# Gathered expert rows moved into the query gap and into the gate-matrix stage of the first layer

## The chip, the cores and the metric

The program runs on one core of a Trainium2 chip. The metric is the time of one execution in device microseconds, lower is better. The engines are TensorE (PE; PEld loads its weights), VectorE (DVE), ScalarE (ACT), GpSimd (POOL) and SyncE (SP). DMAs are issued from SP's queue and from POOL's; both end on the same 16 DMA engines.

## The reference

Two layers of a transformer block over 256 context and 512 latent tokens of width 1024: mixing (a gated recurrence, windowed attention, neighbourhood attention), then a product-key expert layer. The change is in the expert layer alone:

```python
def block(hb):                                   # 128 tokens
    q = (hb @ wq).reshape(128, 8, 2, 128)        # queries: 8 heads, two halves
    s = jnp.einsum('thpd,hpnd->thpn', q, subkeys)
    top_s, top_i = lax.top_k(s, 16)              # per half
    cand_s = top_s[:, :, 0, :, None] + top_s[:, :, 1, None, :]
    best_s, pos = lax.top_k(cand_s.reshape(128, 8, 256), 16)
    idx = ...                                    # 16384 experts, 8 x 16 = 128 per token
    g = jax.nn.softmax(best_s, axis=-1)
    a = jax.nn.gelu(jnp.einsum('td,thkd->thk', hb, u_tab[idx]))
    return jnp.einsum('thk,thkd->td', g * a, v_tab[idx])
```

## The kernel before

A block is 128 tokens; there are six in the first layer (two of context, four latent) and four in the second. The expert table is read as 128 tiles of 128 experts; a tile has a u half and a v half of 512 KB each.

For all but the last two blocks the activations are made in an *up pass* over two blocks (a pair): tile by tile ("step" c) the u half comes into one of four ring slots, ACT copies it to a reduced-precision high part, DVE subtracts to get the low part (`low_gathered`, L2318, the *split*), PE makes three products (L1187, 24 matmuls), ACT applies gelu, and SP stores the 128 x 256 result to DRAM (`hx`). After a few steps the pair's successor gets its *queries*: eight 1 MB tiles of query weights through the same ring, 16 products on PE (L1146) in four PSUM banks, copied out by ACT, then scores per head. DVE then finds the top 16 (`retrieve`): the lists of the first five heads at once, the rest spread over the later steps. POOL multiplies the index tables for it (`products(0)`, `products(1)`).

What a token needs of its 128 experts is then fetched by indirect DMA from POOL's queue. One *activation gather* (`take_activations`, L640) fetches for one rank k the activation of each of 128 tokens, 4 bytes to a partition. One *row gather* (`take_row`, L646) fetches for rank k the v row of each token, 4 KB to a partition, 512 KB in all. DVE adds a row, scaled by gate times activation, into PSUM (`add_row`, L2290 and L2293, the *row sum*; a block's rows go in order into `total`, PSUM banks 2 and 3). A row needs a buffer, and its buffer is free when the row before it there is summed (semaphore `acc_done`).

In the first layer the second up pass has six row buffers (`vU`) and sums the 128 rows of block 0 beside its products, spread evenly over the steps after the queries; PE's queries themselves use banks 0 to 3, so no row is summed before they are over. POOL issues, in order: 32 activations of block 0, two more after each of the 16 query products, then for each of the 128 rows the row and one activation, 64 of block 0 and then `FEW` = 64 of block 1.

Then follows the *gate-matrix stage* (`gbuild`), which builds the gates of the last two blocks for all 16384 experts: 64 groups of four tokens. DVE writes one-hots (L2397, four buffers), ACT weighs them (L1607) and copies the product out (L1612), PE multiplies (L1231). POOL gathers 64 more activations of block 1 meanwhile. The dense stage (`gemm`) sends the last two blocks through all 128 experts of every tile: PE does the up product (L1252, 16 instructions) and the down product (L1261, 8) of each tile, 1 MB to a tile, loaded four ahead. Beside it POOL fetches and DVE sums the rows of blocks 1, 2 and 3: 384 rows in nine buffers and the 256 activations that are left. `row_plan` sets at which step each row is summed (`due`) and in which buffer it lies; DVE waits for each row in its program order, with the product of the gates (L2437) between them. Every stage ends when all of PE, ACT, DVE and POOL have reached its end (`end`).

The second layer has one up pass, sums no rows in it and is not changed: all new paths hang on `beside_products`, which is empty there.

## Time and profile before

| | |
|---|---|
| time, median of 3 runs | 5311.69 us (5302.96, 5311.69, 5311.86) |
| profiled execution | 5303.05 us, its span 5301.4 us |
| busy share of the span | PE 90%, DVE 60%, POOL 37%, ACT 30% |
| moved | 1103 MB, 208 GB/s over the span |
| gathers | 768 of activations (L640), 768 of rows (L646) |

All positions below are microseconds from the first instruction of the profiled execution. Of the first layer, the second up pass lies at about 1480 to 2014, the gate-matrix stage at 2019 to 2130, the dense stage at 2130 to 3084. Busy shares are averages over stages that have different limits, so a stage is read by itself: which engine never rests in it, and who waits for whom.

### The profile page before, as it was taken

Reading aid. Unit: us, or ns where it says so; the run is one execution under the profiler, and the core shown is the slowest. Engines: PE = TensorE matmul, PEld = TensorE weight load, DVE = VectorE, ACT = ScalarE, POOL = GpSimd, SP = SyncE. Lnnn points to the kernel's source line nnn. Section 1 sums busy time; section 2 is a strip of 40 time slices with the busy share of each in tenths; the row PEclk is TensorE's granted clock in tenths of the full one; section 3 lists DMA queues with packets and bytes.
Section 4 is the critical chain, followed back from the end, with each engine's and each line's share of the span. In section 5 each row is a group of like instructions: output and inputs, shape, how many; then the busy total and the mean of one; then the engine's idle time right before and its main releaser. Section 6 shows DMA issues by size and latency. Waiting matters only on the chain.

```text
span 5301.4 us, 76501 instructions
## 1 busy us (share of the span) xinstructions
PE 4760.7 (90%) x25470; PEld 3885.5 (73%) x25470; DVE 3169.2 (60%) x6165; ACT 1580.3 (30%) x3001; POOL 1963.0 (37%) x1948
## 2 busy tenths in 40 slices
PE   8888888999988886999998987789899987999998
PEld 4557677898988885665565655568798986888886
DVE  1563363767558977256565725616375756677777
ACT  1220241353433438100000012314235348232232
POOL 1110121000048876377777511103000007576652
PEclk9888999999999999999999997799999999999999
DMA  3221112464658992599999932111255561899997
GB/s 150 88 95 49 43 33 105 149 218 156 200 166 299 350 367 88 206 374 374 376 372 379 406 140 80 65 55 43 110 172 191 176 190 48 304 370 349 352 373 266
DMA packets 316677, 1103.39 MB, mean 208 GB/s; under 512 B 59392, under 2 KB 108672, under 8 KB 267872
## 3 DMA queue, kind: packets, MB, share of 16 engines
q1 hardware_dynamic: 165024, 648.09, 34.6%
q0 software_dynamic: 151488, 453.35, 23.1%
q8 instruction: 72, 1.18, 0.1%
q14 instruction: 93, 0.76, 0.0%
HBM read 1037.13 MB, written 62.03 MB: 207 GB/s over the span
## 4 chain that ended last, share of the span: by engine, by line
PE 60%; POOL 12%; DVE 10%; issue 8%; DMA 6%; ACT 2%; POOLq 1%; DVEq 0%; ACTq 0%; PEldq 0%; SPq 0%
PE PS L1187 14%; PE PS L1252 12%; PE PS L1276 7%; POOL arena L640 6%; PE PS L1146 5%; DMA arena<-in_experts,arena 5%; PE PS L875 4%; POOL arena L646 4%; PE PS L878 4%; PE PS L1261 3%; PE PS L1108 3%; DVE PS L2293 2%; PE PS L940 1%; PE PS L919 1%; PE PS L997 1%
## 5 line engine op out<-in xcount | busy, mean ns | idle before, releaser
L1187 PE MATMUL PS<-hS,wS 128*128 128x256 f32 x9216 | 1169.8, 291 | 110.7 <-DVE wS L2318 77.5
L1187 PEld LDWEIGHTS PS<-hS,wS 128*128 128x128 f32 x9216 | 1155.0, 199 | 124.8 <-DVE wS L2318 87.4
L2293 DVE SCALAR_TENSOR_TENSOR PS<-arena,PS 128x1024 f32<-128x1024 f32 x762 | 979.7, 1286 | 345.0 <-DMA arena<-in_experts,arena 323.3
L640 POOL DMA_INDIRECT arena<-hx,arena x768 | 849.3, 1106 | 397.4 <-issue 229.5
L646 POOL DMA_INDIRECT arena<-in_experts,arena x768 | 770.5, 1003 | 515.4 <-DVE PS L2293 293.9
L1252 PE MATMUL PS<-hS,ring 128*128 128x256 f32 x4096 | 928.4, 380 | 3.1 <-POOLq L382 3.1
L1252 PEld LDWEIGHTS PS<-hS,ring 128*128 128x128 f32 x4096 | 779.5, 190 | 167.1 <-issue 60.3
L2318 DVE TENSOR_TENSOR wS<-ring,wS 128x1024 fp32r<-128x1024 f32 x384 | 474.2, 1236 | 326.4 <-ACT wS L1545 325.5
L1261 PE MATMUL PS<-ring,arena 128*128 128x512 f32 x1024 | 471.5, 604 | 48.6 <-DVE arena L2437 48.5
L1651 ACT ACTIVATE arena<-PS 128x256 f32<-128x256 f32 x256 | 98.3, 384 | 1192.3 <-PE PS L1252 1185.9
L1545 ACT ACTIVATE wS<-ring 128x1024 fp32r<-128x1024 f32 x384 | 403.7, 1053 | 9.2 <-DMA ring<-in_experts 5.2
L1276 PE MATMUL PS<-wS,gS_ 128*128 128x512 f32 x1536 | 396.9, 407 | 0.0
L1261 PEld LDWEIGHTS PS<-ring,arena 128*128 128x128 f32 x1024 | 193.6, 192 | 258.0 <-issue 188.9
L1553 ACT ACTIVATE arena<-PS 128x256 f32<-128x256 f32 x384 | 147.2, 383 | 681.7 <-PE PS L1187 681.5
L631 POOL TENSOR_TENSOR arena<-arena 128x1024 f32<-128x1024 f32 x30 | 78.2, 2634 | 727.2 <-DVE arena L1901 727.2
L1146 PE MATMUL PS<-arena,ring 128*128 128x256 f32 x1280 | 295.7, 386 | 46.0 <-DMA arena<-in_subk 32.1
L1276 PEld LDWEIGHTS PS<-wS,gS_ 128*128 128x128 f32 x1536 | 289.0, 188 | 60.8
L1146 PEld LDWEIGHTS PS<-arena,ring 128*128 128x128 f32 x1280 | 240.9, 193 | 90.1 <-issue 59.4
L563 POOL TENSOR_TENSOR arena<-arena 128x384 f32<-128x384 f32 (+1 forms) x48 | 37.9, 790 | 608.1 <-DVE arena L2075 512.4
L878 PE MATMUL PS<-ring,arena 128*128 128x256 f32 x1088 | 245.8, 388 | 12.3 <-DVE arena L834 9.2
L878 PEld LDWEIGHTS PS<-ring,arena 128*128 128x128 f32 x1088 | 210.9, 195 | 46.8 <-DVE arena L834 10.0
L875 PE MATMUL PS<-arena,ring 128*128 128x384 f32 (+1 forms) x688 | 235.0, 503 | 6.7 <-PE PS L875 2.4
(302 smaller groups left out, 5399.5 us busy)
## 6 DMA issues: line engine op xcount, KB each, us to landing
ring<-in_experts SPq DMA_DIRECT2D x256, 1024.0 KB
ring<-in_experts SPq DMA_DIRECT2D x384, 512.0 KB
ring<-in_wcat SPq DMA_DIRECT2D x80, 1024.0 KB
hx<-arena SPq DMA_DIRECT2D x384, 128.0 KB
ring<-in_wq SPq DMA_DIRECT2D x40, 1024.0 KB
arena<-in_rpb POOLq DMA_DIRECT2D x96, 128.0 KB, 2.6
arena<-hx,arena POOLq DMA_INDIRECT x768, 6.3
arena<-in_experts,arena POOLq DMA_INDIRECT x768, 7.7
```

The source lines that it names most:

```text
L640: pool.indirect_dma_start(out=aX[n][:, k:k + 1], out_offset=None, in_=src, in_offset=bass.IndirectOffsetOnAxis(ap=at[:, k:k + 1], axis=0)) ...
L646: pool.indirect_dma_start(out=dst, out_offset=None, in_=d["experts"].rearrange("l c p (h f) -> (l c p h) f", h=2), in_offset=bass.Indirect ...
L875: mm = pe.matmul(bank[n % 4][:, 0:end_ - at], w[:, k, m * P:(m + 1) * P], hT[:, k, at:end_], start=(k == 0), stop=(k == KD - 1))
L878: mm = pe.matmul(bank[n % 4][:, 0:TW], hT[:, k, part * P:(part + 1) * P], w[:, k, :], start=(k == 0), stop=(k == KD - 1))
L1146: mm = pe.matmul(bank[n % 4][:, 0:PASS], w[:, m, k, :], hP[:, k, :], start=(k == 0), stop=(k == KD - 1))
L1187: mm = pe.matmul(bank[6 + c % 2][:, 0:PASS], u[:, k, :], hS[:, h, k, :], start=(part == 0 and k == 0), stop=(part == 2 and k == KD - 1))
L1252: mm = pe.matmul(bank[c % 2][:, 0:PASS], u[:, k, :], hS[:, 0, k, :].bitcast(F32), start=(k == 0), stop=(k == KD - 1))
L1261: mm = pe.matmul(bank[4 + 2 * tb + h], gel[2 + c % 2][:, tb * P:(tb + 1) * P], ring[:, sl, D + 512 * h:D + 512 * h + 512], start=start, st ...
L1276: mm = pe.matmul(bank[4 + 2 * tb + h], gS_[:, 2 * (c % 2) + g, tb * P:(tb + 1) * P], wS[:, 2 * (c % 2) + v, 512 * h:512 * h + 512], start= ...
L1545: act.activation(wS[:, 2 * (c % 2), :], ring[:, c % SLOTS, 0:D], ACT.Copy).then_inc(s["xu_hi"], 1)
L2293: op = dve.scalar_tensor_tensor(out=total, in0=row, scalar=aX[n][:, k:k + 1], in1=total, op0=ALU.mult, op1=ALU.add)
L2318: dve.tensor_tensor(wS[:, 2 * (c % 2) + 1, :], ring[:, c % SLOTS, 0:D], wS[:, 2 * (c % 2), :].bitcast(F32), ALU.subtract).then_inc(s["slot ...
```

## The change

Rows of block 0 and block 1 are gathered and summed at other times.

1. In the second up pass the first `LEAD` = 12 rows are gathered right after the 32 first activations, through four of the six buffers, and summed by DVE between its last split ahead of the queries and the lists of the retrieval. The queries of this pass use two PSUM banks instead of four, since banks 2 and 3 hold the sum. The other 116 rows are spread over the steps after the queries.
2. In the same pass `FEW` goes from 64 to 88: 24 more activations of block 1. `SECOND_HALF`, the row at which POOL makes `products(1)`, goes from 68 to 76.
3. In the gate-matrix stage POOL gathers 24 rows of block 1, through three halves of ring slots 2 and 3, and the 40 activations of block 1 that are left, in turns. DVE sums the rows between its one-hots, from group 10 to 52; its loop is written out for this. The block's gates come into the fourth half. SP's first loads into slots 2 and 3 for the dense stage wait for the 24 sums.
4. The dense stage plans 360 rows instead of 384.

```diff
+def beside_gates(layer):
+    return 24 if beside_products(layer) else 0
-def row_plan(blocks, free):
-    lead, total = 2, blocks * P
+def row_plan(blocks, free, taken):
+    lead, total = 2, blocks * P - taken
...
-        FEW = 64
-        SECOND_HALF = 68
+        FEW = 88
+        LEAD = 12
+        SECOND_HALF = 76
+        vG = [ring[:, 2, 0:D], ring[:, 2, D:2 * D], ring[:, 3, 0:D]]
+        gG = ring[:, 3, D:D + P]
...
 # SP, stream(..., rows=P + beside_gates(l) if beside_gates(l) else 0)
+                        if rows and sl == 2 and isinstance(i, int):
+                            sp.wait_ge(s["acc_done"], rows)
...
 # POOL, second up pass
+                        for r in range(LEAD):
+                            if r >= 4:
+                                pool.wait_ge(s["acc_done"], rows0 + r - 3)
+                            take_row(vU[r % 4], r % 4, vA[:, 0], r)
                         for n in range(16):
                             if n == 13:
                                 products(0)
                             pool.wait_ge(s["pq_done"], 16 * t["pass"] + n + 1)
                             take_activations(3, f0, range(32 + 2 * n, 34 + 2 * n))
                         pool.wait_ge(s["s_done"], 8 * (t["pass"] + 1))
-                        for r in range(P):
+                        for r in range(LEAD, P):
                             if r == SECOND_HALF:
                                 products(1)
-                            if r >= len(vU):
+                            j = (r - LEAD) % len(vU)
+                            if r >= LEAD + len(vU):
                                 pool.wait_ge(s["acc_done"], rows0 + r - len(vU) + 1)
-                            take_row(vU[r % len(vU)], r % len(vU), vA[:, 0], r)
-                            if r < P - 64:
-                                take_activations(3, f0, [r + 64])
+                            elif j < 4:
+                                pool.wait_ge(s["acc_done"], rows0 + LEAD - 4 + j + 1)
+                            take_row(vU[j], j, vA[:, 0], r)
+                            if r - LEAD < P - 64:
+                                take_activations(3, f0, [r - LEAD + 64])
                             if r >= P - FEW:
                                 take_activations(0, f0 + 1, [r - (P - FEW)])
...
 # POOL, gate-matrix stage
-                take_activations(0, late[0], range(ahead, built))
+                beside = beside_gates(l)
+                if beside:
+                    pool.dma_start(gG, gx[l, late[0]]).then_inc(s["gx_in"], 16)
+                    rows0, taken = t.get("rows", 0), ahead
+                    for r in range(beside):
+                        if r >= len(vG):
+                            pool.wait_ge(s["acc_done"], rows0 + r - len(vG) + 1)
+                        take_row(vG[r % len(vG)], r % len(vG), vA[:, 1], r)
+                        upto = ahead + (r + 1) * (built - ahead) // beside
+                        take_activations(0, late[0], range(taken, upto))
+                        taken = upto
+                    t["rows"] = rows0 + beside
+                else:
+                    take_activations(0, late[0], range(ahead, built))
...
-                order = [(b, k) for b in late for k in range(P)]
+                order = [(b, k) for b in late for k in range(P)][beside:]
...
 # PE and ACT, queries(nq): bank[n % nq], PE waits for the copy of product n - nq
-                    queries()
+                    queries(2 if f > fb else 4)
...
 # DVE, second up pass
+                    if second:
+                        while taken["rows"] < LEAD:
+                            early_row()
                     steps = retrieve(t["pass"], 32 * (q + 1), 4 * gates_at(l, f) + 1)
...
-                        while second and taken["rows"] < min(P, (c - meet - 1) * P // (PK - 4 - meet)):
+                        while second and taken["rows"] < min(P, LEAD + (c - meet - 1) * (P - LEAD) // (PK - 4 - meet)):
                             early_row()
...
 # DVE, gate-matrix stage
                     def one_hots(i, first):
                         for g in range(GD):
+                            while isinstance(i, int) and own["rows"] < min(beside, (GD * i + g - 8) * beside // 44):
+                                row_beside()
...
+                    if beside:
+                        for i in range(1, PASS // (4 * GD)):
+                            one_hots(i, False)
+                    else:
+                        with dve.Fori(1, PASS // (4 * GD)) as i:
+                            one_hots(i, False)
```

`row_beside` sums one row with `add_row(0, None, vG[k % 3], k % 3, k)`; before the first it multiplies the first 32 activations by their gates (`weigh` with `gG`).

## Rows read from the trace of the kernel before

**Rows 1.** Windows: engines' busy us, then clock, DMA share, GB/s.

```profile
1535.00:1551.00 16.00, 15.85 (x92) 14.21 (x91) 0.64 (x1) 2.36 (x6) 4.72 (x5) 1.00 0.58 223
1612.00:2000.00 388.00, 340.31 (x2612) 332.42 (x2611) 328.53 (x453) 150.42 (x222) 310.09 (x259) 0.95 0.98 354
2020.00:2122.00 102.00, 71.62 (x485) 60.52 (x486) 76.98 (x64) 100.56 (x306) 83.11 (x63) 0.97 0.08 29
2400.00:2950.00 550.00, 501.43 (x1688) 319.52 (x1687) 337.57 (x326) 27.03 (x71) 416.57 (x444) 0.98 0.99 376
2950.00:3083.00 133.00, 130.60 (x448) 84.74 (x446) 90.11 (x87) 7.10 (x19) 55.01 (x57) 1.00 0.89 360
```

**Rows 2.** Groups, 1612 to 2000: busy, mean ns, idle before.

```profile
L646 POOL DMA_INDIRECT arena<-in_experts,arena x128 | 153.9, 1202 | 38.9 <-issue 32.2 <-DVE PS L2293 6.7
L640 POOL DMA_INDIRECT arena<-hx,arena x129 | 151.8, 1176 | 39.3 <-issue 39.3
```

**Rows 3.** Waits: total, times, longest; 1612 to 2000, then 2960 to 3070.

```profile
DVE PS L2293 <- DMA arena<-in_experts,arena: 48.5, 45, 3.4
...
POOL arena L646 <- DVE PS L2293: 6.7, 22, 0.3
...
POOL arena L646 <- DVE PS L2293: 44.5, 43, 2.5
```

**Rows 4.** Groups, 2300 to 2950.

```profile
L646 POOL DMA_INDIRECT arena<-in_experts,arena x289 | 272.4, 942 | 89.2 <-issue 77.2 <-DVE PS L2293 12.0
...
L640 POOL DMA_INDIRECT arena<-hx,arena x226 | 215.6, 954 | 69.0 <-issue 69.0
```

**Rows 5.** Timeline of POOL in the second up pass: start, length.

```profile
1526.49 1.33 POOL L640 DMA_INDIRECT arena<-hx,arena  x1 [0.30 <-issue]
1543.00 0.95 POOL L640 DMA_INDIRECT arena<-hx,arena  x1 [15.19 <-PE PS L1146]
...
1595.91 9.30 POOL L631 TENSOR_TENSOR arena<-arena 128x1024 f32<-128x1024 f32 x4
...
1670.54 1.86 POOL L646 DMA_INDIRECT arena<-in_experts,arena  x1 [0.30 <-DVE PS L2293]
```

**Rows 6.** Timeline of DVE in the second up pass.

```profile
1551.18 0.87 DVE L1810 MAX8 arena<-arena 128x8 f32<-128x128 f32 x4 [15.54 <-ACT arena L1511]
...
1559.58 0.87 DVE L1810 MAX8 arena<-arena 128x8 f32<-128x128 f32 x4 [0.63 <-ACT arena L1511]
...
1609.33 2.36 DVE L2318 TENSOR_TENSOR wS<-ring,wS 128x1024 fp32r<-128x1024 f32 x2 [1.55 <-ACT wS L1545]
...
1670.36 1.22 DVE L2318 TENSOR_TENSOR wS<-ring,wS 128x1024 fp32r<-128x1024 f32 x1
```

**Rows 7.** Groups of the gate-matrix stage, 2015 to 2130.

```profile
L640 POOL DMA_INDIRECT arena<-hx,arena x64 | 85.3, 1333 | 31.9 <-issue 19.2 <-POOLq L382 12.7
L2397 DVE TENSOR_TENSOR wS<-iota,arena 128x1024 fp32r<-128x1024 f32 x64 | 78.2, 1225 | 31.3 <-PE PS L1231 25.0 <-POOLq L382 6.3
```

**Rows 8.** DMA issues, median us to landing; 1612 to 2000, then 2020 to 2125.

```profile
arena<-in_experts,arena POOLq DMA_INDIRECT x128, 7.5
...
arena<-hx,arena POOLq DMA_INDIRECT x64, 2.7
```

**Rows 9.** Timeline of DVE near the dense stage's end.

```profile
3064.91 2.68 DVE L2293 SCALAR_TENSOR_TENSOR PS<-arena,PS 128x1024 f32<-128x1024 f32 x2 [1.87 <-DMA arena<-in_experts,arena]
```

**Rows 10.** Timeline of the gate-matrix stage's first and last work.

```profile
2019.05 4.63 DVE L2397 TENSOR_TENSOR wS<-iota,arena 128x1024 fp32r<-128x1024 f32 x4 [6.33 <-POOLq L382]
...
2127.48 0.60 ACT L1612 ACTIVATE arena<-PS 128x512 f32<-128x512 f32 x1 [0.77 <-PE PS L1231]
...
2130.28 0.57 POOL L719 DMA_DIRECT2D arena<-ix  x1 [5.98 <-POOLq L382]
```

**Rows 11.** Timeline of PE in the dense stage, one product twice.

```profile
3059.79 3.60 PE L1261 MATMUL PS<-ring,arena 128*128 128x512 f32 x8
...
3066.68 3.60 PE L1261 MATMUL PS<-ring,arena 128*128 128x512 f32 x8
```

More of the change, by code:

```diff
@@ L404, in _, with stream @@
             tally = {"tiles": 0}
-            def stream(src, count, width=TILE_F, dense=None):
+            def stream(src, count, width=TILE_F, dense=None, rows=0):
                 base = tally["tiles"]
@@ L495, in _ @@
                 sp.dma_start(hS[:, 0].bitcast(F32), hP).then_inc(s["h_in"], 16)
-                stream(d["experts"][l], PK, dense=l)
+                stream(d["experts"][l], PK, dense=l, rows=P + beside_gates(l) if beside_gates(l) else 0)
         @block.gpsimd
@@ L725, in _ @@
                 v_at = {b: (vC if early and b >= f0 + 2 else vA)[:, b % 2] for b in late}
-                due, buf, prev = row_plan(len(late), buffers_free(l))
+                due, buf, prev = row_plan(len(late), buffers_free(l), beside)
                 rest = [(n, k) for n in range(len(late)) for k in range(built if n == 0 else 0, P)]
@@ L1115, in _, with queries @@
                 t["y"] = base + OUT_TILES * (NB - fb)
-                def queries():
+                def queries(nq=4):
                     ps_ = t.get("pass", 0)
@@ L1504, in _, with queries @@
                 t["tiles"] += (FIRST if l == 0 else 0) + LATE[l] + IN_TILES + OUT_TILES
-                def queries():
+                def queries(nq=4):
                     ps_ = t.get("pass", 0)
@@ L1577, in _ @@
                         step_gathered(meet - 1, c, 0, last=(c == SLOTS - 1))
-                    queries()
+                    queries(2 if f > fb else 4)
                     high_gathered(meet, 0, WQ_TILES)
@@ L2271, in indices, with weigh @@
                     dve.tensor_copy(v_to, vF)
-                def weigh(n, q, loads):
+                def weigh(n, q, loads, gates=None):
                     t[f"taken{n}"] = t.get(f"taken{n}", 0) + (q == 0)
@@ L2278, in weigh @@
                     part = slice(32 * q, 32 * q + 32)
-                    link(dve.tensor_tensor(aX[n][:, part], aX[n][:, part], gX[n][:, part], ALU.mult))
+                    link(dve.tensor_tensor(aX[n][:, part], aX[n][:, part], (gX[n] if gates is None else gates)[:, part], ALU.mult))
                 def add_row(n, y, row, j, k):
@@ L2333, in early_row @@
                             weigh(3, k // 32, t["gates"])
-                        add_row(3, yU, vU[k % len(vU)], k % len(vU), k)
+                        j = k % 4 if k < LEAD else (k - LEAD) % len(vU)
+                        add_row(3, yU, vU[j], j, k)
                     if second:
@@ L2388, in _, with row_beside @@
                     gb = ps_ * (PASS // 4)
+                    beside = beside_gates(l)
+                    own = {"rows": 0}
+                    def row_beside():
+                        k = own["rows"]
+                        own["rows"] = k + 1
+                        if k == 0:
+                            t["gates"] = t.get("gates", 0) + 1
+                            weigh(0, 0, t["gates"], gG)
+                        add_row(0, None, vG[k % len(vG)], k % len(vG), k)
                     def one_hots(i, first):
                         for g in range(GD):
+                            while isinstance(i, int) and own["rows"] < min(beside, (GD * i + g - 8) * beside // 44):
+                                row_beside()
                             if not first:
@@ L2401, in _ @@
                     one_hots(0, True)
-                    with dve.Fori(1, PASS // (4 * GD)) as i:
-                        one_hots(i, False)
+                    if beside:
[4 more added lines that the diff above has]
+                            one_hots(i, False)
+                    assert own["rows"] == beside
                     end(f"gbuild{l}{b0}")
@@ L2414, in _ @@
                     late = beside_dense(l)
-                    due, buf, prev = row_plan(len(late), buffers_free(l))
-                    order = [(n, k) for n in range(len(late)) for k in range(P)]
+                    due, buf, prev = row_plan(len(late), buffers_free(l), beside)
+                    order = [(n, k) for n in range(len(late)) for k in range(P)][beside:]
                     r0 = t.get("rows", 0)
```

8 lines of the change are left out of this document (4 added, 4 removed).

## Prediction

> **What bounds the kernel now.** I read the cores line first (one core), then the chain of waits, which names the stages: in the first layer's second up pass, gate-matrix stage and dense stage it runs largely through rows arriving by indirect DMA. The table by stretch [rows 1] shows why one engine's mean says nothing: in the up pass after the queries (1612 to 2000) and in the dense stage (2400 to 2950) the DMA engines are busy 0.98 and 0.99 of the time and PE has gaps, while in the query gap (1535 to 1551) VectorE has 0.64 us of work, and in the gate-matrix stage the transfers are idle (0.08) and ScalarE is full (100.6 of 102 us).
>
> The groups and the waits of the up pass decide between POOL and the transfers. Its 257 gathers cost 1.18 and 1.20 us each and 0.30 us of issue before the next [rows 2], 1.49 us together and 384 of 388 us: POOL never rests. VectorE waits 48.5 us there for rows, while POOL's 22 pauses behind VectorE are never over 0.3 us, which is its usual issue [rows 3]: the six row buffers are not short. So POOL's issue sets the pace there. In the dense stage a gather costs 0.94 + 0.30 = 1.245 us [rows 4], and from 2300 to 2950 POOL's 515 of them fill 641 of 650 us. Only after 2960, with no small gathers left, does POOL truly wait for buffers: 44.5 us in 43 waits of up to 2.5 us [rows 3].
>
> Why 1.49 in one place and 1.245 in the other: a gather that starts while VectorE runs a two-operand instruction on SBUF is held until 0.82 us after its end. The gather of 1670.54 lasts 1.86 us, to 1672.40, and the split beside it ran from 1670.36 to 1671.58 [rows 5, 6]. In the gate-matrix stage every gather is caught (mean 1333 + 300 ns, one per one-hot instruction) [rows 7]. Row sums, which add into PSUM, are all that VectorE does for long in the dense stage, and there nothing is held.
>
> **Part 1, twelve rows ahead of the queries.** POOL is free from 1527.8 to 1543.0 and VectorE from 1535.6 to 1551.2 [rows 5, 6]. Four rows are issued at once. The other eight wait for their buffer: issue, landing, sum. A small gather lands in 2.7 us in a quiet stretch and a row in 7.5 in the busy one [rows 8]; with query weights loading beside it (DMA 0.58) I take 5 us. A sum costs 1.34 us when it follows its own kind [rows 9]. Rows 0 to 3 end at 1541.3, row 4 lands at 1542.6, rows 4 to 7 end at 1548, row 8 lands at 1549.2, row 11 ends at 1554.6, so 3.4 us after the gap. The score lists behind it have waits of 0.6 us to give up [rows 6], and the first split after the queries waits 1.55 us for ScalarE anyway [rows 6]; the POOL products of 1595.91 may move by half a us. Cost 0.5 us; bounds 0 (landing in 4 us) and 4 us (nothing absorbed). POOL's pairs of activations behind the twelve rows start some 6 us late and catch up at 2.5 us a pair against the queries' 4. Query products in two banks instead of four: each waits for a copy made a whole product earlier, so 0; if the copies sat behind the score copies it would be a few tenths for each of fourteen.
>
> **Part 2, the rest of the second up pass.** POOL had 128 rows + 64 activations of this block + 64 of the next = 256 gathers; now 116 + 64 + 88 = 268. Bytes fall by 12 x 0.52 MB, but POOL is the bound: 12 x 1.245 = +14.9 us with the holds going by splits (one a step, as many as before), 12 x 1.49 = +17.9 if they go by gathers. I take +15, since each split catches about one gather. Between rows 40 and 76 there are three gathers to a row, elsewhere two, and a step then takes 4.6 us (1.074 rows x 3 x 1.245 + 0.6 of holds) instead of 3.3; POOL stays full, so the sum does not change, except that the first rows, at 3.3 us a step, come close to VectorE's own work (up to +3). Bounds: +10 (a third of the holds vanish with fewer row sums in the way) and +18. POOL's second products come 64 rows into this stretch instead of 68, ahead of the lookups that need them: 0.
>
> **Part 3, 24 rows in the gate-matrix stage.** POOL's count stays 64: 24 rows for 24 activations (and one gates load, 0.6). What changes is that VectorE now waits, in order, for rows. Row k is due at one-hot 10 + 1.83k; the first at 14.5 us after the stage's first one-hot (4.6 for four, then six at 1.64). POOL puts 1 + 40/24 = 2.67 gathers to a row: 3.32 us if none is held, 4.36 at 1.63 each. VectorE needs 1.83 x 1.13 (back to back, [rows 10]) + 1.34 = 3.4 us a row; ScalarE only 1.83 x 1.64 = 3.0. I take 3.8: of two one-hots in a row only the first can hold a gather, by about 0.5, because the next one starts 0.82 + 0.30 us after the first's end, when the second is done. The first three buffers go at once; row 3 and the activations queued behind it on POOL wait for the first sum (15.9), and row 5 is issued at 24 us, row 23 at 24 + 18 x 3.8 = 92.4; landing 4 us (2.7 + 0.52 MB at about 400 GB/s), sum and one-hot 2.5: 98.9. Twelve groups of ScalarE remain, 19.7, and 1.6 for the last copy: 120.2. Before, the last copy ended at 2128.08, 109.0 after the same start, and the next stage began 2.2 us on [rows 10]. So +11. Bounds: at VectorE's 3.4 us row 23 is summed at about 94 instead of 97.7, so +7; at 4.36 it is +21. SP's queue, with all later dense tiles behind it, waits for the 24 sums; then ring slots 2 and 3 load, 2 MB in some 6 us, under the 19.7: nothing. They would cost 6 us if the twelve groups were not there. The loop written out saves VectorE's branches, off the path.
>
> The Trainium skill (SBUF — State Buffer, Who interferes with whom) lets a two-input VectorE instruction take only the read interface and infers that descriptor writing goes on beside it; by that a gather would cost 1.245 here and this part would be the +7 and the sum -5.5. The held gather above [rows 5, 6] speaks against it.
>
> **Part 4, the dense stage.** 360 rows instead of 384. The program's planner gives 3.19 rows a step in the steady part instead of 3.44; with 256 activations over the first 304 (328) rows that is 5.87 instead of 6.12 gathers, at 1.245 us 7.31 instead of 7.62 us a step, both above PE's 6.89 from one product to the same of the next [rows 11]. POOL finishes the activations 24 x 1.245 = 30 us earlier; at that point VectorE is 0.65 step less far (+4.6), and the last 19 steps have 0.13 MB less each (-2.5). Sum -28. Bounds: -33 (12.6 MB at 376 GB/s, if transfers were the bound) and -20 (holds and late rows keep some).
>
> **Sum.** +0.5 + 15 + 11 - 28 = -1.5 us. The profiled execution took 5303.05 us (span 5301.4), so 5301.5 by its own count. The runs shown lie at 5303 and 5312, median 5311.69; -1.5 from there is **5310 us**, no change. 0.2% is 10.6 us, about what a measurement of this kernel can tell from none.
>
> **Rivals.**
> *Transfers bound the up pass.* For it: DMA 0.98 busy. Against: POOL's full row and no buffer wait. Then 6.3 MB less at 354 GB/s gives -18 instead of +15: -18 + 11 - 28 = -35, 5277. The Trainium skill (SBUF — State Buffer, A bandwidth-pool intuition that's wrong (but worth ruling out)) gives some 358 GB/s of HBM to a core and calls it the usual bound; both stages would sit on it, and the time would be this one. Here the dense stage moves 376 GB/s over 550 us [rows 1], so the figure is no ceiling. Chance 0.14.
> *Small prices all at their low ends:* +10, +7, -31: -14, 5298. For it: row sums hold no gather, and both stages get more of them in POOL's way. Chance 0.16.
> *Slower: the gate-matrix stage is throttled by POOL.* Place: VectorE's wait for rows 6 to 23; price 4.36 us a row, +21, with +18 in the up pass: +12, 5323. It decides once a row takes over 4.3 us there. For it: every gather of that stage is held now. Against: VectorE would be idle part of each row. Chance 0.18.
> *Slower: the three-gather stretch starves PE and the gap does not hide the twelve rows:* +4 + 21 + 13 - 25 = +13, 5325. Chance 0.08.
> *No net change*, the forecast: 0.44. Its own range is 5300 to 5321.
>
> **Chances and range.** Faster by over 0.2%: 0.14 + 0.16 = 0.30; within: 0.44; slower: 0.18 + 0.08 = 0.26. The range runs from 5286, which leaves most of the first rival out, to 5331, the slower cases with some 5 us of run to run.
>
> **What would show it.** Right: the query gap filled with twelve row sums, first list at about 1554; last row of the up pass summed some 15 us later; POOL without pauses there; VectorE waiting for rows in the gate-matrix stage, which ends some 11 us later relative to its start; dense steps of 7.3 us in the middle and that stage 28 us shorter. Wrong: POOL pausing for buffers in the up pass (then transfers or VectorE bound it), no waits for rows in the gate stage, or dense steps that stay at 7.6.

## The result, and the profile after

The changed kernel takes 5323.68 us (median of 8 runs, 5316.04 to 5332.59) against 5304.46 for the kernel before beside it (8 runs, 5298.49 to 5311.86): ratio 1.0034, 95% interval 1.0024 to 1.0044. It is slower by some 18 us. Forecast was no change, with 0.26 for slower. The profiled execution has a span of 5321.3 us against 5301.4.

To see where the 19.9 us lie I cut the first layer at five instructions of the timeline and give the time between them: **A** from the second up pass's first split to the first split after the queries; **B** from there to the end of that pass's last split; **C** to the first one-hot; **D** to the dense stage's first gate product; **E** to the end of its last gate product. The changed kernel and all runs below, one profiled execution each. Outside the five stretches these executions differ by up to 11 us (3706.9 to 3717.8), so what an edit does to a stage is read from its column and not from the ratio alone:

| | A | B | C | D | E | ratio to before |
|---|---|---|---|---|---|---|
| before | 127.9 | 399.0 | 10.7 | 117.9 | 937.8 | |
| after | 135.1 | 411.4 | 16.7 | 134.9 | 915.1 | 1.0034 |
| after - before | +7.2 | +12.4 | +6.0 | +17.0 | -22.7 | sum +19.9 |
| gap rows alone | 135.2 | 389.4 | 14.1 | 115.0 | 939.5 | 0.9992 |
| four gap rows | 126.6 | 394.2 | 10.7 | 116.9 | 939.1 | 0.9985 |
| 24 activations alone | 126.3 | 426.8 | 16.1 | 113.8 | 939.8 | 1.0045 |
| gate rows, no gap rows | 128.1 | 432.3 | 14.6 | 136.1 | 916.2 | 1.0050 |
| gate rows to the end | 137.3 | 409.5 | 14.1 | 125.3 | 914.3 | 1.0016 |
| two query banks alone | 126.5 | 394.7 | 10.7 | 116.5 | 939.2 | 1.0001 |
| one-hots' numbers in PSUM | 136.3 | 409.8 | 14.5 | 118.2 | 915.3 | 1.0012 |
| activations into idle POOL | 127.1 | 400.4 | 10.8 | 116.8 | 936.8 | 1.0005 |
| PSUM, four gap rows | 128.2 | 413.8 | 16.5 | 117.4 | 914.3 | 1.0009 |
| fewer activations (44 + 84), PSUM | 126.3 | 391.0 | 16.0 | 118.1 | 939.9 | 1.0003 |
| half gap rows | 128.5 | 411.4 | 15.6 | 135.4 | 916.3 | 1.0034 |
| combined | 128.2 | 391.0 | 14.3 | 115.7 | 913.9 | 0.9947 |

The windows of the changed kernel that answer to [rows 1]: the query gap with the twelve sums, the up pass after the queries, the gate-matrix stage, the middle of the dense stage. Columns as there.

```profile
1535.00:1563.00 28.00, 27.15 (x144) 23.55 (x143) 15.51 (x14) 4.27 (x10) 12.11 (x13) 1.00 0.92 371
1620.00:2020.00 400.00, 342.64 (x2600) 332.67 (x2599) 313.82 (x437) 150.21 (x222) 316.64 (x272) 0.94 0.92 327
2044.00:2169.00 125.00, 84.31 (x486) 73.85 (x487) 103.90 (x89) 103.88 (x306) 85.05 (x65) 0.81 0.39 119
2450.00:3000.00 550.00, 517.94 (x1764) 333.85 (x1763) 331.64 (x323) 28.43 (x74) 408.82 (x435) 0.98 0.99 377
```

The gap's transfers went from 0.58 to 0.92; the up pass fell from 0.98 to 0.92 with POOL still full; in the gate-matrix stage ScalarE is no longer full (104 of 125 us, as VectorE); the dense stage moves what it moved before, with PE fuller.

The query gap, answering to [rows 5, 6]: VectorE's timeline first, then POOL's products and the first split behind the queries.

```profile
1535.29 1.29 DVE L2321 TENSOR_SCALAR PS<-arena 128x1024 f32<-128x1024 f32 x1
1536.77 1.29 DVE L2324 SCALAR_TENSOR_TENSOR PS<-arena,PS 128x1024 f32<-128x1024 f32 x1 [0.19 <-DMA arena<-in_experts,arena]
1540.55 1.29 DVE L2324 SCALAR_TENSOR_TENSOR PS<-arena,PS 128x1024 f32<-128x1024 f32 x1 [2.49 <-DMA arena<-in_experts,arena]
1544.29 1.29 DVE L2324 SCALAR_TENSOR_TENSOR PS<-arena,PS 128x1024 f32<-128x1024 f32 x1 [2.46 <-DMA arena<-in_experts,arena]
...
1561.91 1.29 DVE L2324 SCALAR_TENSOR_TENSOR PS<-arena,PS 128x1024 f32<-128x1024 f32 x1 [1.21 <-DMA arena<-in_experts,arena]
1563.11 0.87 DVE L1841 MAX8 arena<-arena 128x8 f32<-128x128 f32 x4
```

```profile
1604.48 9.31 POOL L642 TENSOR_TENSOR arena<-arena 128x1024 f32<-128x1024 f32 x4 [9.10 <-DVE arena L1932]
...
1616.28 2.36 DVE L2349 TENSOR_TENSOR wS<-ring,wS 128x1024 fp32r<-128x1024 f32 x2
```

The twelve sums take 27.8 us instead of the 16 that 1.34 each would make, VectorE waits for nearly every row by itself, the first list comes at 1563.1 instead of 1551.2, and POOL's products, which cost no wait before, now wait 9.10 us for VectorE's lists. These are the last of those lists, first in the kernel before, then in the changed one:

```profile
1589.09 4.63 DVE L1901 TENSOR_TENSOR arena<-arena,iota 128x1024 f32<-128x1024 f32 x4
```

```profile
1599.76 4.63 DVE L1932 TENSOR_TENSOR arena<-arena,iota 128x1024 f32<-128x1024 f32 x4
```

They end 10.7 us later. Before, POOL's products began 2.2 us after them (1595.91 against 1593.72), and the first split then waited 1.55 us for ScalarE [rows 5, 6]. These two slacks absorb some 3.7 us, and the other 7 are paid at the first split.

The gate-matrix stage's groups, answering to [rows 7]:

```profile
L2446 DVE TENSOR_TENSOR wS<-iota,arena 128x1024 fp32r<-128x1024 f32 x64 | 76.0, 1221 | 15.9 <-POOLq L390 9.7 <-PE PS L1262 6.2
L651 POOL DMA_INDIRECT arena<-hx,arena x40 | 58.3, 1458 | 12.2 <-issue 12.2
...
L2324 DVE SCALAR_TENSOR_TENSOR PS<-ring,arena,PS 128x1024 f32<-128x1024 f32 x23 | 29.6, 1287 | 14.4 <-DMA ring<-in_experts,arena 14.4
L657 POOL DMA_INDIRECT ring<-in_experts,arena x24 | 26.2, 1090 | 8.1 <-issue 6.4 <-DVE PS L2321 0.9 <-DVE PS L2324 0.8
```

Until its last gather at 2150 POOL pauses 1.7 us in all for buffers, and VectorE waits 14.4 us for rows: POOL sets the rate. The sum of row 5 begins 31.0 us after the first one-hot, that of row 23 at 105.5, so 4.14 us a row; the last copy ends 130.5 us after the start, 109.0 in the kernel before.

### The profile page after: what moved, and what is told of

Same layout as the page of the kernel before. It is cut to its first block, busy times and chain, and to the rows that moved or that the text cites. A ratio compares the mean times of both kernels' runs of the same rounds, so it can differ in the third digit from the quotient of the medians.

```text
span 5321.3 us, 76369 instructions
## 1 busy us (share of the span) xinstructions
PE 4770.7 (90%) x25470; PEld 3901.6 (73%) x25470; DVE 3162.1 (59%) x6165; ACT 1585.2 (30%) x3001; POOL 1954.0 (37%) x1949
## 4 chain that ended last, share of the span: by engine, by line
PE 58%; POOL 12%; DVE 10%; issue 9%; DMA 7%; ACT 3%; POOLq 1%; ACTq 0%; DVEq 0%; PEldq 0%
PE PS L1218 13%; PE PS L1283 12%; POOL arena L651 7%; PE PS L1307 7%; DMA arena<-in_experts,arena 6%; PE PS L906 4%; PE PS L1177 4%; PE PS L909 4%; POOL arena L657 4%; PE PS L1292 3%; PE PS L1139 3%; DVE PS L2324 2%; PE PS L971 1%; PE PS L950 1%; PE PS L1028 1%
## 5 line engine op out<-in xcount | busy, mean ns | idle before, releaser
L2324 DVE SCALAR_TENSOR_TENSOR PS<-arena,PS 128x1024 f32<-128x1024 f32 x739 | 950.1, 1286 | 353.0 <-DMA arena<-in_experts,arena 318.9
L651 POOL DMA_INDIRECT arena<-hx,arena x768 | 835.2, 1087 | 357.1 <-issue 231.4
L657 POOL DMA_INDIRECT arena<-in_experts,arena x744 | 748.8, 1006 | 526.9 <-DVE PS L2324 332.4
L1262 PE MATMUL PS<-wS,arena 128*128 128x128 f32 x1024 | 163.7, 311 | 89.3 <-ACT arena L1638 89.0
```

What stands on the lines that cost most here:

```text
L651: pool.indirect_dma_start(out=aX[n][:, k:k + 1], out_offset=None, in_=src, in_offset=bass.IndirectOffsetOnAxis(ap=at[:, k:k + 1], axis=0)) ...
L657: pool.indirect_dma_start(out=dst, out_offset=None, in_=d["experts"].rearrange("l c p (h f) -> (l c p h) f", h=2), in_offset=bass.Indirect ...
L2324: op = dve.scalar_tensor_tensor(out=total, in0=row, scalar=aX[n][:, k:k + 1], in1=total, op0=ALU.mult, op1=ALU.add)
```

## Experiments

**The gap rows alone** (changed kernel, without gate-stage rows and the 24 activations).

```diff
-    return 24 if beside_products(layer) else 0
+    return 0
-        FEW = 88
+        FEW = 64
```

> The changed kernel without its gate-stage rows: twelve rows ahead of the queries, 64 activations of the next block in the up pass as before, 64 in the gate-matrix stage, dense stage as before. If POOL's count of gathers sets the up pass (my theory): from the first split after the queries to the last 244 gathers instead of 256, 399 us less 15 to 18, so 381 to 384; the first split after the queries stays about 7 us late, so the whole is 8 to 11 us faster than before. Rival, the order of rows and splits on VectorE sets that pass: 399 again, and the whole about 7 us slower.

Measured: 5299.16 us, ratio 0.9992 (0.9981 to 1.0002). A keeps its +7.3, B is 9.6 us shorter, not 15 to 18, and the whole shows no clear change where I expected 8 to 11 us less. Twelve gathers less are worth less than twelve more.

**The 24 activations alone.** `FEW = 88` in the kernel before, nothing else.

> The kernel before with 88 instead of 64 activations of the next block in the second up pass, and so 40 instead of 64 in the gate-matrix stage; no row is moved. If POOL's gathers set the up pass: 24 more at 1.245 to 1.49 us, so it goes from 399 to 429 to 435 us; nothing else moves (the gate-matrix stage keeps its 118 us, which ScalarE sets), so the whole is 30 to 36 us slower. Rival, the transfers set the up pass (24 gathers carry 0.03 MB each): under 5 us more in all.

Measured: 5332.23 us, ratio 1.0045 (1.0028 to 1.0063); B +27.8, 1.16 us for each gather; the whole is some 24 us slower where I expected 30 to 36. POOL's groups of 1612 to 2027, answering to [rows 2]:

```profile
L640 POOL DMA_INDIRECT arena<-hx,arena x152 | 173.2, 1139 | 46.3 <-issue 46.3
L646 POOL DMA_INDIRECT arena<-in_experts,arena x128 | 153.0, 1196 | 38.9 <-issue 29.7 <-DVE PS L2293 9.1
```

They fill 411 of 415 us. That transfers alone bound the pass, the rival of the prediction, is out: 24 gathers of 128 times 4 bytes, 0.01 MB in all (not 0.03 MB each, as I had it), moved its end by nearly their full issue time.

**The gate-stage rows without the gap rows.**

```diff
-        LEAD = 12
-        SECOND_HALF = 76
+        LEAD = 0
+        SECOND_HALF = 68
-                            elif j < 4:
+                            elif LEAD and j < 4:
```

> The changed kernel with no row ahead of the queries: 128 rows, 64 and 88 activations after them, and 24 rows with 24 activations in the gate-matrix stage. Against the kernel with the 88 activations alone it differs by the gate-stage rows only: +17 us from the stage's first one-hot to the dense stage's first product, -23 in the dense stage, so it is about 6 us faster than that one. In absolute terms 24 to 30 us slower than the kernel before, and the first split after the queries is where it was before (no 7 us). Rival, the gap rows cost nothing and POOL's count is not what matters in the up pass: then it is no more than 10 us slower than the kernel before.

Measured: 5335.4 us, ratio 1.0050 (1.0031 to 1.0069). Against the run before it D is +22.3 and E -23.6, and the whole is 3 us slower instead of 6 faster, no measurable difference: moving the 24 rows gave nothing. A is back at 128.1.

**Rows spread over more groups.** `// 44` becomes `// 54` in the one-hots' loop.

> The changed kernel with its 24 gate-stage rows due over 54 of the groups instead of 44, so that the last comes two groups before the end instead of twelve. Theory: the rows' rate is set by POOL's held gathers, 4.1 us a row, whatever group they are due at, so the last row is summed at about 105 us after the stage's first one-hot as now, but 10 more groups of ScalarE (1.65 us each) lie before it: the last copy at 114 to 118 instead of 130.5 us. If loading ring slots 2 and 3 is then no longer under the groups, up to 6 us of that come back ahead of the dense stage. The whole: 7 to 16 us faster than the changed kernel, so 2 to 11 us slower than before or so. Rival, the rows are late because VectorE and ScalarE work in turns (a row delays every one-hot behind it, whatever its place): the last copy stays at 127 to 131 us, and the whole is that of the changed kernel.

Measured: 5313.14 us, ratio 1.0016 (1.0006 to 1.0026), some 10 us below the changed kernel; D 125.3. The last copy ends 120.9 us after the first one-hot, between the 114 to 118 of the theory and the 127 to 131 of the rival: the last row's sum ends at 114.5 instead of 106.8, so the rows came more slowly too (4.36 us each). Ten more groups do fit under the rows, but the run alone does not decide between POOL and the turns of VectorE and ScalarE; the run with the numbers in PSUM does.

**Four rows in the gap instead of twelve** (and neither gate rows nor more activations).

```diff
-        LEAD = 12
-        SECOND_HALF = 76
+        LEAD = 4
+        SECOND_HALF = 72
```

> As the run with the gap rows alone, but with four rows ahead of the queries instead of twelve (no gate-stage rows, 64 activations in each place). Theory: the 7 us at the first split come from rows that wait for a buffer to be summed and refilled, three rounds of issue, landing and sum; the first four take none, so their sums end by 1545 us and the first split is back at 1608 to 1610 us. The pass after it then issues 252 gathers: 399 less 3 to 5. Whole: 3 to 5 us faster than before or no difference. Rival, any row that is loaded beside the query weights slows these: the first split is still 3 us late or more.

Measured: 5294.35 us, ratio 0.9985 (0.9975 to 0.9994); A 126.6, nothing lost. But my reason was not the right one. VectorE's timeline in that run:

```profile
1535.97 1.29 DVE L2321 TENSOR_SCALAR PS<-arena 128x1024 f32<-128x1024 f32 x1 [4.48 <-DMA arena<-in_experts,arena]
1539.85 1.29 DVE L2324 SCALAR_TENSOR_TENSOR PS<-arena,PS 128x1024 f32<-128x1024 f32 x1 [2.59 <-DMA arena<-in_experts,arena]
1543.58 2.68 DVE L2324 SCALAR_TENSOR_TENSOR PS<-arena,PS 128x1024 f32<-128x1024 f32 x2 [2.45 <-DMA arena<-in_experts,arena]
```

Even rows that wait for no buffer arrive 3.7 to 3.9 us apart beside the query weights (the fourth is there with the third).

**Half the bytes in the gap rows.** `take_half` fetches the first half of a row and leaves out the second.

```diff
-                            take_row(vU[r % 4], r % 4, vA[:, 0], r)
+                            take_half(vU[r % 4], r % 4, vA[:, 0], r)
```

> The changed kernel, but each of its twelve gap rows moves only half of its bytes (0.26 MB, the first half of the buffer; another row's data, so the result differs). Number, order, buffers and sums of the rows stay. What is open is why the twelve sums end at 1563 instead of the 1554.6 that was forecast. Theory, the transfers: from 1528 to 1563 the DMA engines are 0.92 to 0.99 busy and move 6.3 MB of rows and 6.6 MB of query weights at 369 GB/s; with 3.1 MB of rows that is 26 us instead of 35, so the last sum ends at 1553 to 1556 and the first split after the queries comes 127 to 130 us after the pass's first split instead of 135. Rival, the rounds of issue, landing and sum through four buffers take their time whatever the bytes: the last sum still ends after 1560 and the first split stays 133 us or more behind the first. The whole by the theory: 5 to 8 us faster than the changed kernel.

Measured: A 128.5 instead of 135.1, as the transfers' theory has it. The pass began 4.0 us later in this execution, so its last sum (1560.65) has to be read from the pass's first split: 75.5 us instead of 82.0. The issues' view gives the rows' landing, first the changed kernel, 1528 to 1563, then this one:

```profile
DMA packets 2942, 12.91 MB, mean 369 GB/s; under 512 B 468, under 2 KB 596, under 8 KB 2170
...
arena<-in_experts,arena POOLq DMA_INDIRECT x11, 8.5
```

```profile
DMA packets 2488, 10.20 MB, mean 291 GB/s; under 512 B 611, under 2 KB 823, under 8 KB 1719
...
arena<-in_experts,arena POOLq DMA_INDIRECT x12, 4.2
```

The whole stayed at 5321.55 us, ratio 1.0034 (1.0022 to 1.0045), 2 us below the changed kernel where I expected 5 to 8, so the gain is shown at the first split and not in the whole: the five stretches together are 6.0 us shorter than in the changed kernel's profile, and the rest of that execution is 4.5 us longer. The start of the pass alone differs by up to 3 us to either side from one profiled execution to the next.

**Two query banks alone.** `queries(2 if f > fb else 4)` and its `nq`, in the kernel before.

> The kernel before with the second pair's query products in two banks instead of four and nothing else. Theory: each product waits for a copy made a product earlier, so nothing: the first split after the queries at 1609 to 1610 us, the whole within 0.1% of the kernel before. Rival: the two banks make up part of the 7 us; then the first split is 2 to 7 us late here. Since nothing else changes, the run also shows how far the stages vary from one execution to another, above all the step from the last split to the first one-hot, 10.7 us before and 14 to 17 in every other run so far.

Measured: ratio 1.0001 (0.9991 to 1.0011), A 126.5: they cost nothing. The other stages show the spread of one kernel: B 394.7 against 399.0, the rest within 1.4 us. So a gain of 4 us in B is within what one kernel shows. C is again 10.7.

**The one-hots' numbers from PSUM.** `iota` is the row of numbers with which the one-hots compare; one copy puts it into PSUM ahead of the stage.

```diff
-                            dve.tensor_tensor(ones2[g], iota[:, :].unsqueeze(1)...
+                            dve.tensor_tensor(ones2[g], PS[0][:, 0:P].unsqueeze(1)...
+                    link(dve.tensor_copy(PS[0][:, 0:P], iota[:, :]))
                     one_hots(0, True)
```

> The changed kernel, but the row of numbers that the one-hots compare with is copied once into PSUM at the start of the gate-matrix stage (both layers), so that a one-hot reads one operand from SBUF and one from PSUM. Theory: an indirect gather is held while VectorE runs an instruction with two SBUF operands; without the hold a gather takes 0.94 us plus 0.30, a row with its 1.67 activations 3.3 to 3.5 us instead of 4.14, and the last copy of the stage is 11 to 15 us earlier, 116 to 120 us after the first one-hot. Rival 1: the gathers are slowed by VectorE's or ScalarE's traffic whatever the operands' place: gathers keep 1.3 us and more, and the stage keeps its 130.5. Rival 2: the rows' landing and the turns between VectorE and ScalarE set the rate: the gathers fall to 0.94 but the stage gains under 4 us. The whole by the theory: 11 to 15 us faster than the changed kernel, 3 to 8 slower than before.

Measured: 5310.18 us, ratio 1.0012 (1.0002 to 1.0021). The groups of the stage:

```profile
L2446 DVE TENSOR_TENSOR wS<-PS,arena 128x1024 fp32r<-128x1024 f32 x64 | 75.5, 1211 | 5.5 <-PE PS L1262 5.4
...
L651 POOL DMA_INDIRECT arena<-hx,arena x40 | 37.9, 947 | 12.2 <-issue 12.2
L2324 DVE SCALAR_TENSOR_TENSOR PS<-ring,arena,PS 128x1024 f32<-128x1024 f32 x23 | 29.2, 1271 | 0.0
L657 POOL DMA_INDIRECT ring<-in_experts,arena x24 | 22.7, 947 | 13.3 <-issue 6.4 <-DVE PS L2321 5.0 <-DVE PS L2324 1.9
```

Activations fell from 1458 to 947 ns, the one-hot itself is no slower, VectorE's wait for rows went from 14.4 us to none, and D from 134.9 to 118.2. The hold belongs to the place of VectorE's second operand. With it gone a row takes 3.27 us and the last copy ends at 113.9 us instead of 130.5; in the seven profiles without gate-stage rows it ends at 109.0 to 109.6, so the 24 rows now cost the stage some 4.5 us, and the dense stage keeps its -22.5.

**Activations into POOL's idle time** (kernel before).

```diff
+                        take_activations(3, f0, range(32, 32 + 12))
                         for n in range(16):
...
-                            take_activations(3, f0, range(32 + 2 * n, 34 + 2 * n))
+                            take_activations(3, f0, range(44 + 3 * n, 47 + 3 * n))
...
-                            if r < P - 64:
-                                take_activations(3, f0, [r + 64])
+                            if r < P - 92:
+                                take_activations(3, f0, [r + 92])
```

> The kernel before, with 28 activations of the first block moved into time that POOL idles in: twelve in the gap ahead of the queries (15 us without work) and three instead of two beside each of the sixteen query products. No row moves, VectorE's order is untouched. After the queries 228 gathers are left instead of 256. If POOL's gathers set that pass by themselves (1.0 to 1.2 us for each of the 24 added in the earlier run): 399 less 28 to 33, the whole 0.5 to 0.6% faster. Rival, the transfers are close behind (141 MB in that stretch, at 376 to 385 GB/s 366 to 375 us, and twelve rows fewer gained only 9.6 us): the pass ends at 375 to 385 and the whole is 14 to 24 us faster. Rival, VectorE's order of rows and splits: 395 or more, no measurable gain.

Measured: ratio 1.0005 (0.9995 to 1.0015), B 400.4. The first row is issued 9 us late (1621.95 against 1612.94), which is my edit's fault; but POOL then pauses, as it did not in [rows 3]. The diff shows the numbers for the names that stand in the kernel. Waits of 1612 to 2000 and the window of 1700 to 1800:

```profile
POOL arena L647 <- DVE PS L2296: 35.9, 40, 2.9
```

```profile
DVE PS L2296 <- DMA arena<-in_experts,arena: 37.4, 38, 3.2
```

```profile
1700.00:1800.00 100.00, 90.66 (x705) 87.75 (x705) 93.33 (x179) 43.55 (x63) 62.37 (x49) 0.97 1.02 388
```

VectorE waits for rows, POOL for VectorE, and the DMA engines are full. By its length the pass fits the last rival, that VectorE's order of rows and splits sets it; VectorE's waits for rows speak against that, but with the first rows late this run alone does not settle it.

**Fewer activations in the up pass** (kernel before, with the PSUM operand; `FEW = 44`, `BUILT = 84`).

> The kernel before with the one-hots' row of numbers in PSUM and 20 activations moved from the up pass to the gate-matrix stage (44 and 84 instead of 64 and 64). No row moves and POOL's work beside the queries is as before. If POOL's gathers alone set the up pass: 236 instead of 256, 20 to 24 us less (375 to 379). If transfers and VectorE's waits for rows stand right behind (the 24 added cost 1.16 each and the 28 removed gave nothing, but there the first rows were late too): 385 to 397. The gate-matrix stage: 84 gathers at 1.245 us are 104.6 us, as long as ScalarE's work, so 117 to 121 where every gather held would make it 137. The whole: 2 to 14 us faster than before, or 20 to 24 by the first theory.

Measured: ratio 1.0003 (0.9994 to 1.0013), so the 2 to 14 us that I expected of the whole did not come. B is 391.0, in the second theory's range: 20 gathers less gave 4 to 8 us (against 394.7 and 399.0), and C took 5.3 back. POOL as the pass's only bound falls. The gate-matrix stage took 84 gathers in its old time, at 946 ns each.

**PSUM operand and four gap rows, the 24 activations kept.** The last two edits on the changed kernel, `LEAD = 4`.

> The changed kernel with the one-hots' row of numbers in PSUM and four gap rows instead of twelve; 88 activations of the next block in the up pass as in the change, so 276 gathers after the queries. Theory: the first split is back by 7 to 8 us, the pass after it takes 8 gathers more than in the change (+4 to +10: 415 to 422 us), gate-matrix and dense stages as in the run with PSUM (118 and 915). The whole within 5 us of that run, 6 to 14 us slower than the kernel before: what is left of the change's loss is the 24 activations in the up pass. Rival, those activations are not the cause: the pass after the queries stays under 400 and the whole is 15 us faster than before.

Measured: 5307.0 us, ratio 1.0009 (1.0000 to 1.0018); A 128.2, B 413.8. What the gap gave back the pass took. The activations stay as the cause of B.

**Combined.**

```diff
-        FEW = 88
-        LEAD = 12
+        FEW = 76
+        LEAD = 4
+                        take_activations(3, f0, range(32, 36))
+                        done = 36
                         for n in range(16):
...
-                            take_activations(3, f0, range(32 + 2 * n, 34 + 2 * n))
+                            take_activations(3, f0, range(done, done + 3 - n % 2))
+                            done += 3 - n % 2
...
-                            if r - LEAD < P - 64:
-                                take_activations(3, f0, [r - LEAD + 64])
+                            if r - LEAD < P - done:
+                                take_activations(3, f0, [r - LEAD + done])
...
-                        upto = ahead + (r + 1) * (built - ahead) // beside
+                        upto = ahead if r < 2 else ahead + 12 + (r - 2) * 32 // 21
                         take_activations(0, late[0], range(taken, upto))
                         taken = upto
+                    take_activations(0, late[0], range(taken, built))
```

with the PSUM operand, `SECOND_HALF = 72` and `// 48` in the one-hots' loop.

> A version put together from what the runs showed, on top of the changed kernel: the one-hots' row of numbers in PSUM, four rows ahead of the queries instead of twelve, twelve of the first block's activations moved to POOL's idle time there (four before the queries, eight beside them) so that 76 instead of 88 activations of the next block share the up pass with 252 gathers in all, and in the gate-matrix stage 24 rows due over 48 groups, twelve activations issued while VectorE waits for its tenth one-hot, 32 among the rows and eight behind them. By the theory, against the kernel before: first split after the queries 0, the pass after it -3 to -8 (252 gathers, 2 MB less), the gate-matrix stage 0 to +5, the dense stage -23: 21 to 31 us faster, 0.4 to 0.6%. Rival, every row moved out of a saturated stage is paid for where it goes: the gate-matrix stage or the first split takes 15 us or more back, and less than 0.2% is gained.

Measured: 5274.22 us against 5302.12, ratio **0.9947 (0.9933 to 0.9960)**, 28 us faster than before and some 49 faster than the change. Its windows:

```profile
1620.00:2000.00 380.00, 332.48 (x2583) 322.50 (x2583) 328.40 (x449) 149.03 (x219) 296.28 (x251) 0.97 0.98 355
2014.00:2119.00 105.00, 71.67 (x483) 60.64 (x484) 101.64 (x89) 101.64 (x305) 72.64 (x77) 0.96 0.48 144
2400.00:2950.00 550.00, 517.40 (x1769) 333.31 (x1768) 330.63 (x323) 28.35 (x74) 409.57 (x435) 0.99 0.99 376
```

In the gate-matrix stage VectorE and ScalarE are now both full, and the transfers, at 0.08 there in [rows 1], carry 0.48. Against the kernel before, the gain lies in the dense stage (-23.9 us) and the up pass (-8.0, of which 4 are within the spread of B), less 3.6 between the stages.

## Why the prediction was wrong

No term had the wrong sign; four of five were off the same way, and together they make the 21.4 us between -1.5 and +19.9. Two of them took the sum out of no change: the gap, priced at +0.5, and the way from one stage to the next, put at nothing without a reason. Without their 12.7 us the sum would have been +7.2, less than 0.2%. That 5323.68 lies near the times of the two slower rivals is in part luck: the second names a gap that hides too little, at +4, but neither has the 6.0 us between the stages.

*Part 1: +7.2 instead of +0.5, and beyond its bound of 4. This is the step that failed.* I took 5 us from issue to landing because the DMA engines were 0.58 busy in the gap. But the query weights keep loading there: 12.9 MB from 1528 to 1563, 6.3 of them rows, at 369 GB/s are 35 us, and that is when the sums end. The landing took a median of 8.5 us. Half the bytes in as many rows gave the lost time back, four whole rows lost none. I also put the lateness of VectorE at what its lists wait for, 0.6 us; the place that decides lies behind them, at POOL's products, which had 2.2 us of slack, and the split behind those had 1.55. The two banks cost nothing, as forecast.

*Part 2: +12.4 for a forecast +15.* The size holds; the reason holds on one side only. Gathers added cost about their full issue (24 cost 27.8 to 32), gathers removed, with no row among them, gave 0.2 to 0.4 us each where 20 went, and nothing where 28 went and the first rows were late: the transfers stand right behind POOL, at 1.02 and 388 GB/s as soon as it pauses. That they are the second bound is read from the waits; no run changed the bytes of that stage alone. The stretch with three gathers to a row was as forecast: from 1725.8 to 1857.3 there are 28 steps, 4.7 us each for 4.6.

*Between the stages: +6.0, not in the prediction.* 2.7 of it is the pass's last 32 matmuls, 6.75 us instead of 4.10, and that is TensorE's clock: the granted clock was 0.56 beside them, so mostly the lower of its two levels (1.2 GHz), and 1.00, the upper (2.4 GHz), in the kernel before (first two rows below), though PE had waited about as long for the split ahead of them, 2.68 and 2.95 us. In seven of the other runs they take 4.09 to 4.10 us, in five 5.35 to 5.59. Why the clock fell here is not shown. The other 3.3 is POOL's own end of stage: VectorE waits 9.68 us on it instead of 6.33 [rows 10].

```profile
2044.41 4.63 DVE L2446 TENSOR_TENSOR wS<-iota,arena 128x1024 fp32r<-128x1024 f32 x4 [9.68 <-POOLq L390]
```

Those matmuls in the kernel before and in the changed one:

```profile
2007.23 4.10 PE L1187 MATMUL PS<-hS,wS 128*128 128x256 f32 x32 [2.95 <-DVE wS L2318]
```

```profile
2026.59 6.75 PE L1218 MATMUL PS<-hS,wS 128*128 128x256 f32 x32 [2.68 <-DVE wS L2349]
```

Their windows, before and after, then those of the dense stage's first products, before and after; columns as in [rows 1]:

```profile
2007.20:2011.40 4.20, 4.17 (x35) 4.17 (x36) 1.11 (x1) 0.41 (x2) 0.00 (x0) 1.00 0.40 156
2026.60:2033.40 6.80, 6.80 (x35) 6.80 (x36) 1.07 (x1) 0.41 (x2) 0.00 (x0) 0.56 0.25 96
2129.60:2137.00 7.40, 7.37 (x21) 6.02 (x22) 0.12 (x1) 0.38 (x1) 3.72 (x6) 0.59 0.21 63
2175.00:2179.00 4.00, 4.00 (x19) 3.53 (x20) 0.00 (x0) 0.18 (x1) 3.26 (x6) 1.00 0.38 113
```

*Part 3: +17.0 instead of +11, inside its bounds, but with luck.* The forecast went by the stage's last copy: 120.2 us after the first one-hot, 11 later than before. It came at 130.5, so 21.5 later, at the bound of +21. Behind it 4.4 us came back that the forecast did not have. 1.5 of them is PE's earlier start after the last copy; 2.9 is the clock again, this time the other way (last two rows above): the first products of the dense stage ran at 0.59 in the kernel before and at 1.00 in the changed one. First the kernel before, then the last copy and the same products in the changed one:

```profile
2129.63 10.12 PE L1252 MATMUL PS<-hS,ring 128*128 128x256 f32 x32 [2.19 <-POOLq L382]
```

```profile
2174.32 0.60 ACT L1643 ACTIVATE arena<-PS 128x512 f32<-128x512 f32 x1 [0.77 <-PE PS L1262]
...
2175.00 7.17 PE L1283 MATMUL PS<-hS,ring 128*128 128x256 f32 x32 [0.72 <-ACTq L390]
```

Of the 10.3 us from 120.2 to 130.5, 3.0 is the start, the sum of row 5 at 31.0 instead of 28, and 6.1 the rate. It was 4.14 us a row, not 3.8. I had let a pair of one-hots hold half a us; the activations alone are 0.51 us over their 947 ns, 1.67 to a row, and the row's own gather is 0.14 over: 1.0 us a row on top of 3.32, so 4.3 for POOL over all 24 rows. The rival that named this place set its turning point at 4.3; its time, 5323, is the measured one, but with +18 in the up pass and nothing for the gap and between the stages: its mechanism came here, and its sum agrees by luck. The Trainium skill (SBUF — State Buffer, Who interferes with whom) says that a VectorE instruction with at most one SBUF input, outside its two-port modes, does not contend with GpSimd; the run with the PSUM operand agrees (947 ns for each gather). It infers from its own cases that the two-input form leaves descriptor writing alone; here that form held the gathers, 1458 ns, and the change of the operand's place alone freed them (a gather itself reads its list of rows from SBUF; no run here separates that from its descriptor writing).

*Part 4: -22.7 instead of -28.* From gate product 24 to 120 a step went from 7.59 to 7.34 us, for 7.62 to 7.31: POOL issued less, but its waits for buffers rose to 25.9 us. This is its group from 2450 to 3000, against 12.0 us in the longer window of [rows 4]:

```profile
L657 POOL DMA_INDIRECT arena<-in_experts,arena x242 | 228.7, 945 | 85.3 <-issue 59.5 <-DVE PS L2324 25.6 <-DVE PS L2321 0.3
```

Of the signs that I named, the waits for rows in the gate-matrix stage, the full POOL of the up pass and the shorter dense steps came; the first list at 1554 did not (1563).

## What to carry to other kernels

An idle engine is not an idle place: before work is moved into a gap, add up the bytes that both loads bring there and divide by the rate, and follow the lateness to the next wait that has no slack, which may be on another engine. When two limits stand close together, adding costs the full price and removing gives little, so the price of an edit is tested in both directions. And before a few us between two stages are put down to an edit, read the granted clock on both sides: here it made +2.7 in one place and -2.9 in the next. When gathers slow down beside one instruction, try another place for one of its operands before the work is moved.

## What was unexpected of the hardware

Copying one operand of a two-operand VectorE instruction to PSUM took the gathers beside it from 1458 (activations) and 1090 (rows) to 947 ns at no cost to the instruction itself (1221 and 1211 ns).

POOL's end of the up pass: VectorE's wait for it was 6.33 us in the kernel before and with two query banks alone, but 9.68 in the changed kernel and 8.3 in the combined one. In the table C is 10.7 or 10.8 in four kernels and 14.1 or more in all others; part of that is the clock of the last 32 matmuls. From the end of PE's last work of the pass to the first one-hot it is 7.06 us in those four and 9.4 to 11.3 in all others. The four have 64 activations of the next block in the up pass, but so has the run with the gap rows alone, at 10.4. This stays open.
